# Turning the first rows by products with diag(1/rms), with products of zeros ahead of them and the constants on another DMA queue

### What is the reference?

```python
def rmsnorm(x, w, eps=NORM_EPS):
    xf = x.astype(jnp.float32)
    y = xf * lax.rsqrt(jnp.mean(xf * xf, axis=-1, keepdims=True) + eps)
    return (y * w.astype(jnp.float32)).astype(x.dtype)

def reference(x, norm_w, w_in0, ...):
    h = x                                   # (1, 1024, 1024) float32
    for layer in range(DEPTH):              # DEPTH = 2
        i = layer // 2
        hn = rmsnorm(h, norm_w[layer])
        if layer % 2 == 0:
            h = h + gla_rwkv_mixer(hn, w_in0[i], ...)   # begins with proj = hn @ w_in0[i]
        else:
            h = h + swa_mixer(hn, w_in1[i], ...)
    return rmsnorm(h, final_norm_w)
```

### Which lines change?

Three things change, all in `project0`. The rows are no longer scaled: VectorE writes diag(1/rms) for each tile of rows (ident times the inverted root, 128x128), and TensorE computes rows^T times diag(1/rms) as a float32 matmul where it transposed against ident. In the first pair the four products of tile 0 for the first four banks are issued before tile 1 is scaled. Ahead of the constants' wait TensorE runs 12 float32 products of 128x256 zeros, which wait on one more memset. The three constants are asked for on ScalarE's queue, ahead of its first activation, and VectorE waits for them before the first diag.

```diff
--- before.py
+++ after.py
@@ -318,6 +318,9 @@
             return A0[:, PAIRS - 1, :].rearrange("p (k c) -> p k c", k=KT)
         return (xw if n == at[W0_GLOW] else RAW[:, 1, 0:T]).rearrange("p (k c) -> p k c", k=KT)
 
+    rows_scale = [VT[:, 0, t * P:(t + 1) * P] for t in range(TT)]
+    idle = VT[:, 1, 0:2 * P]
+    WARM = 12
     CAST_HERE = 3
     tile_bank = [PS[0:2], PS[2:4]]
 
@@ -343,9 +346,6 @@
         def _(sp):
             for t in range(TT):
                 sp.dma_start(XR[:, t, :], x[:, t, :]).then_inc(row_in[t], 16)
-                if t == 0:
-                    for dst, src in const_loads:
-                        sp.dma_start(dst[:], src).then_inc(const_in, 16)
                 if t == 1:
                     for n in range(2):
                         sp.dma_start(landing(n), w0t[W0_ORDER[n]]).then_inc(w_in[n], 16)
@@ -395,14 +395,24 @@
         def _(pe):
             def turn_rows(i, ks):
 
+                def turn(j, k):
+
+                    return pe.matmul(PS[4 + (i * KT + k) % 4][:, j * P:(j + 1) * P], XR[:, 2 * i + j, k * P:(k + 1) * P],
+                                     rows_scale[2 * i + j], start=True, stop=True)
+
+                early = 4 if i == 0 else 0
+                if early:
+                    pe.wait_ge(scaled, 1)
+                    for k in range(early):
+                        turn(0, k)
                 pe.wait_ge(scaled, 2 * (i + 1))
                 for k in ks:
                     g = i * KT + k
                     if g >= 4:
                         pe.wait_ge(kept_low, g - 3)
-                    for j in range(2):
-                        last = pe.transpose(PS[4 + g % 4][:, j * P:(j + 1) * P], XR[:, 2 * i + j, k * P:(k + 1) * P], ident[:])
-                    last.then_inc(turned, 1)
+                    if k >= early:
+                        turn(0, k)
+                    turn(1, k).then_inc(turned, 1)
 
             def part(n, i, some=None, quarter=None, low_last=False):
 
@@ -473,6 +483,9 @@
                                          xw[rows, h * HB:(h + 1) * HB], start=True, stop=True)
                 last.then_inc(low_done, 1)
 
+            pe.wait_ge(eps_set, 2)
+            for _ in range(WARM):
+                pe.matmul(PS[0][:, 0:2 * P], idle[:, 0:P], idle, start=True, stop=True)
             pe.wait_ge(const_in, 16 * len(const_loads))
             QUARTERS = TT // 2
             turn_rows(0, range(KT))
@@ -582,7 +595,9 @@
 
         @block.scalar
         def _(act):
-            act.wait_ge(eps_set, 1)
+            for dst, src in const_loads:
+                act.dma_start(dst[:], src).then_inc(const_in, 16)
+            act.wait_ge(eps_set, 2)
             act.activation(sd[:, 0:1], eps, ACT.Sqrt).then_inc(rooted, 1)
             act.wait_ge(rooted, 1)
             def square(t):
@@ -749,17 +764,17 @@
         @block.vector
         def _(dve):
             dve.memset(eps, EPS).then_inc(eps_set, 1)
+            dve.memset(idle, 0.0).then_inc(eps_set, 1)
             def norm(t):
                 dve.wait_ge(rooted, t + 2)
                 dve.reciprocal(rs[:, t:t + 1], sd[:, t:t + 1]).then_inc(inverted, 1)
                 dve.wait_ge(inverted, t + 1)
-                dve.tensor_scalar(XR[:, t, :], XR[:, t, :], rs[:, t:t + 1], None, ALU.mult).then_inc(scaled, 1)
-
+                dve.tensor_scalar(rows_scale[t], ident[:], rs[:, t:t + 1], None, ALU.mult).then_inc(scaled, 1)
+
+            dve.wait_ge(const_in, 16 * len(const_loads))
             norm(0)
             norm(1)
             for i in range(TT // 2):
-                if i == 0:
-                    dve.wait_ge(const_in, 16 * len(const_loads))
                 cols = slice(i * 2 * P, (i + 1) * 2 * P)
                 for k in range(KT):
                     g = i * KT + k
```

### What did one profiled run look like?

How to read it: one execution, slowest core, us unless ns; L and a number is a source line. 1 busy time by engine, 2 the same in 40 slices (tenths; PEclk the granted TensorE clock), 3 DMA queues, 4 the chain that set the end, 5 groups by cost and what they waited for, 6 DMA issues and landing times. The chain is left out here.

```text
span 531.1 us, 12211 instructions; the slowest of 8 cores (524.4 to 531.1 us)
## 1 busy us (share of the span) xinstructions
PE 471.9 (89%) x5128; PEld 393.2 (74%) x5128; DVE 344.9 (65%) x680; ACT 275.8 (52%) x502; POOL 97.6 (18%) x104
## 2 busy tenths in 40 slices
PE   0989989799999999978998999778869998999995
PEld 0779667588787688978878889667756554898983
DVE  2764648893856699987965656447875276484472
ACT  3855966956858437453034555456775333123332
POOL 2301000000001430000013000065574000814501
PEclk9999999989999999989997989969999999999999
DMA  8901122121212321389300000080000096577301
GB/s 217 322 6 33 48 79 79 41 80 40 80 40 80 85 76 39 87 238 237 84 3 4 4 4 4 2 317 4 3 1 2 1 309 246 158 226 254 118 1 41
DMA packets 21831, 49.05 MB, mean 92 GB/s; under 512 B 2096, under 2 KB 13456, under 8 KB 21264
## 3 DMA queue, kind: packets, MB, share of 16 engines
q1 hardware_dynamic: 21776, 48.26, 29.6%
HBM read 47.73 MB, written 0.52 MB: 91 GB/s over the span
## 5 line engine op out<-in xcount | busy, mean ns | idle before, releaser
L242 PE MATMUL ps<-HNH,WH 128*128 128x256 f32 (+2 forms) x208 | 65.0, 335 | 6.5 <-ACT SG L621 3.6
L242 PE MATMUL ps<-HNL,WH 128*128 128x256 f32 (+2 forms) x208 | 63.5, 328 | 0.0
L242 PEld LDWEIGHTS ps<-HNH,WH 128*128 128x128 f32 x208 | 41.0, 197 | 15.0 <-issue 8.1
L962 POOL TENSOR_TENSOR KBG<-BK,G 64x256 f32<-64x256 f32 x60 | 37.4, 643 | 77.5 <-PE ps L1403 76.4
L233 PE MATMUL ps<-HNH,WH 128*128 128x512 f32 (+2 forms) x144 | 49.9, 346 | 0.0
L233 PE MATMUL ps<-HNL,WH 128*128 128x512 f32 (+2 forms) x144 | 48.6, 338 | 0.0
L233 PE MATMUL ps<-HNH,WL 128*128 128x512 f32 (+2 forms) x144 | 48.6, 338 | 0.0
L242 PEld LDWEIGHTS ps<-HNL,WH 128*128 128x128 f32 x208 | 41.2, 198 | 2.8
L245 PE MATMUL ps<-HNH,WL 128*128 128x256 f32 (+2 forms) x208 | 37.4, 323 | 1.0 <-DVE WL L818 1.0
L245 PEld LDWEIGHTS ps<-HNH,WL 128*128 128x128 f32 x208 | 31.5, 194 | 4.2 <-DVE WL L818 1.4
L233 PEld LDWEIGHTS ps<-HNH,WH 128*128 128x128 f32 x144 | 27.7, 192 | 4.6 <-issue 2.0
(11 more groups left out here) (314 smaller groups left out, 1166.4 us busy)
## 6 DMA issues: line engine op xcount, KB each, us to landing
WR<-in_w0t SPq DMA_DIRECT2D x15, 512.0 KB, 4.2
GV<-in_w1t SPq DMA_DIRECT2D x10, 512.0 KB, 5.1
BK<-in_x SPq DMA_DIRECT2D x8, 512.0 KB, 11.7
A<-in_w0t SPq DMA_DIRECT2D x8, 512.0 KB, 4.1
WO<-in_wout SPq DMA_DIRECT2D x1, 4096.0 KB, 14.8
BK<-in_wout SPq DMA_DIRECT2D x1, 4096.0 KB, 22.4
W1B<-in_w1t SPq DMA_DIRECT2D x8, 512.0 KB, 5.2
RAW<-in_w0t SPq DMA_DIRECT2D x6, 512.0 KB, 4.8
```

Source lines behind the costliest of these rows:

```text
L242: pe.matmul(out, ah, b, start=(k == 0 and i == 0), stop=False)
L962: last = pool.tensor_tensor(KBG[d % 2][rows, :, at_half, :], BK[rows, i, :, cols(d)], G[rows, :, d:d + 1].to_broadcast([C, PAIRS, C]), ALU ...
```

### What were the times without the change?

| what | value |
|---|---|
| time, median of 3 runs | 532.27 us (lowest 530.44, highest 580.29) |
| span of the profiled execution, slowest core | 531.1 us (cores 524.4 to 531.1) |
| PE busy, share of the span | 471.9 us, 89% |
| PEld busy | 393.2 us, 74% |
| DVE busy | 344.9 us, 65% |
| ACT busy | 275.8 us, 52% |
| POOL busy | 97.6 us, 18% |
| HBM read | 47.73 MB |

### Did it help?

The edit cost 1.1% of the run time.

The changed kernel took 537.57 us, the median of 4 runs (536.35 to 538.74), where the kernel before took 533.11 us over its 4 runs beside it. The ratio is 1.0112, with a 95% interval of 1.0073 to 1.0151: about 6 us slower, with 3.9 to 8.0 us inside the interval.

The account below looks back on a forecast made before the run. TensorE, starved in the first 50 us for rows, weights and scaled rows, was taken as the bound. A lead of some 4 us by about 32 us, minus 1.3 us for two half turns, left 2.7 us: 529.2 us, range 527.0 to 531.8.

Parts of the forecast that it names:

- its own sum: Whole start: a lead of some 4 us by about 32 us, minus 1.3 us, net some 2.7 us at 50 us.
- the step that failed: Start: first turn at about 9.8 instead of 12.48 us, first product at about 13.2 instead of 15.99, 2.8 us earlier.
- The second rows and the first weight tile land 1.3 us earlier.: Row queue: without three constant loads in front, loads landed at 9.06 and 10.74 us should land about 1.3 us earlier.
- The 128x128 write takes an estimated 0.2 us: VectorE, before the first turn: a 1.56 us scaling becomes a 128x128 write of 0.2 us, by its eighth of the elements.
- VectorE interferes less: First weights: low part done at about 13.1 instead of 14.54 us, a little of it from less interference by VectorE.
- The zeros keep TensorE at its fast pace: TensorE, at the start: zero products remove the slow pace of seven products, about 0.1 us extra each, 0.7 us.
- Each half turn costs 0.65 us more; the waits before the pairs shrink.: Later pairs: eight products 1.75 us against 1.10, last two half turns cost 1.3 us; waits of 0.84 and 1.95 us shrink.
- The rival way to be slower: Turns: products take four times a transpose, adding some 20 us less 5, ending near 545 us; slower by over 2%: 0.03.
- What is saved before should be kept to the end.: Whole kernel: TensorE is busy without a gap from 37.9 to 51 us, so time saved before stays saved.

### Why was the prediction wrong?

The prediction gave 529.2 us (527.0 to 531.8), about 3 us faster (its own sum, 2.7 us off 532.27, gives 529.6); the kernel took 537.57 us, at a ratio of 1.0112 to the kernel before, with an interval of 1.0073 to 1.0151. About 6 us slower, in two parts: TensorE's first projection product starts 3.6 us later (20.08 instead of 16.52 us, medians of the cores), and the stretch behind it up to the last projected part of the start is 2.4 us longer (27.2 instead of 24.7).

**The main cause, of most of the first 3.6 us: VectorE now has to wait for the constants, and then runs into GpSimd.** This is the step that failed. The prediction had the first turn (the transposition of the first two tiles of rows) start at about 9.8 us and the first product at 13.2; on the slowest core they came at 13.05 and 20.06. It counted the constants only as loads that leave the front of the row queue. It did not ask when they land, nor who waits for them. Scaling rows in place needs no constant; writing the diag, ident times 1/rms, does. On ScalarE's queue the last constant, bdones, took 10.5 us to land instead of 4.3, and VectorE's wait for it ended at 11.8 us (median), about 4 us after ScalarE had the first rows' root. By then GpSimd was splitting the first weights: on the slowest core the second diag took 2.32 us instead of 0.29 and ended with GpSimd's instruction. With GpSimd held back until the diags were written the first product stood at 16.47 us and the ratio was 1.0061; with the constants alone put back on SyncE's queue it stood at 17.38 and the ratio was 1.0030 (1.0002 to 1.0058). With constants and zeros moved but the rows scaled and transposed as before the kernel was even faster, 0.9969 (0.9943 to 0.9994), and the first product 1.6 us early (14.91): the late constants did harm only where VectorE waited for them. The products alone, with the constants on SyncE's queue and no zeros, put the first product at 16.88 us, 0.4 us late. Of the distance to the measured 20.08, 4.8 us come only when the products meet the new queue. The Trainium skill, "SBUF — State Buffer", section "SBUF: two separate sides", says of the port pair that VectorE and GpSimd share: it "is an exclusive lock, not a bandwidth split". The trace agrees: on three of the eight cores the first of the two diags was held, 1.91 to 2.16 us, on a fourth 2.29, and on the other four the second, for 2.32, each until 0.1 us behind the end of GpSimd's instruction.

**"The second rows and the first weight tile land 1.3 us earlier."** Half right. The second rows were taken up at 8.78 us instead of 9.89 (medians), 1.1 us earlier, but the first rows at 6.48 instead of 5.15, 1.3 us later, and GpSimd began on the weights at 11.36 instead of 11.55, and the weights, which the forecast had done at 13.1 us, were done at 15.26 on the slowest core. The DMA engines are full from 9 us on (289 GB/s at a share of 1.01), and asking for the constants on another queue took no bytes away. For the constants, the Trainium skill, "DMA: Bandwidth & Descriptors", section "Queues, rings and completion order", says that each DMA engine goes round between the queues it has work for, packet by packet. The trace is in keeping with it: from 3 to 9 us on the slowest core 350 packets of the constants' queue ran beside 354 of the row queue, 0.18 MB beside 1.31 MB. In the kernel before, with all in one queue, 449 packets under 2 KB ran within 2 us, from 4 to 6 us. That one small packet for each large one is why the constants landed late is argued from these counts, since no run here changed the packet size; the counts and the landing times are measured.

**"The 128x128 write takes an estimated 0.2 us" and "VectorE interferes less".** Undisturbed the diag took 0.29 us, a small miss. Beside GpSimd's product it took 2.32, eight times that. The profile of before had the warning: a scaling of 0.75 us took 1.56 us beside GpSimd's cast. The prediction used it as a cost to be removed, not as a sign that a short instruction can be held by a long one.

**"The zeros keep TensorE at its fast pace", 0.7 us gained.** Failed. The zeros ended at 8.8 us on the slowest core; TensorE was idle for 4.2 us, the granted clock fell to 0.50 (1.2 GHz), and 24 passes took 4.92 us. Without the zeros the ratio was the same, 1.0112, and the first passes came 0.21 us apart, as with them. The kernel before ran its first turns at the slow pace too, spaced 0.21 us. With 24 products of zeros, which last into the turns, the clock stayed at 1.00 and the first product came at 18.36 us (ratio 1.0082), 1.1 us sooner after the second diag. The Trainium skill, "TensorE: Matmul & The Clock Gate", section "What's actually happening", gives 1.2 GHz as the state of an idle TensorE; the trace agrees, with 0.50 granted after the idle stretch. The prediction never worked out the time at which the zeros end beside the time at which the turns start.

**"Each half turn costs 0.65 us more; the waits before the pairs shrink."** The right mechanism, with the term mis-sized: this is the second step that failed, 2.4 of the 6 us. A half turn (eight transposes, or eight products of two passes) took 1.70 us to the next product instead of 0.79 to 0.85, so about 0.9 more; the row that the prediction used (1.10 us for eight) included the latency behind the last pass, which the next products overlap. It charged only the last two half turns, 1.3 us; measured, the six behind the first product cost 4.3 us (10.5 instead of 6.2). Of the waits that were to pay for it (0.84, 1.95 and 0.49 us before the three pairs, slowest core) 0.94, 0.61 and none were left, and all that isn't half turns took 16.7 us instead of 18.5: 1.9 us won back, and 2.4 us net lost. The first turn wasn't charged either: at full pace and with undisturbed diags its 32 passes took 4.3 us to the first product, where the 16 transposes had taken 3.5. With products for the first pair only, the stretch was 24.6 us instead of 27.2 and the ratio 1.0056: the doubled passes are 2.5 us of the loss.

**The rival way to be slower** in the prediction was a product at four times the cost of a transpose, ending at 545 us. That did not happen: the passes doubled, as estimated. What was missed is how many of them stand on the path, and who waits for the constants.

**"What is saved before should be kept to the end."** This held within the noise, with the sign turned: TensorE's last mark of the start is 5.85 us late and the kernel ends about 6 us late (3.9 to 8.0).

What stays open: how the 3.6 us divide on each core between the late constants, the collision and the clock, since they feed each other (the later the diag, the longer TensorE is idle, the slower its turns), and the landing of the constants differs by some 0.6 us between executions. The runs bound them, and the parts overlap: the constants' queue is worth 2.7 us at the first product, holding GpSimd back 3.6 us (0.6 us of it an earlier landing, and some of it the clock, which stayed up on four of the eight cores), the clock 1.1 us.

### What carries over to other kernels?

When an operand changes from data to a constant, list who waits for the constant and when it lands; a small load beside a busy queue is not early because it was asked for early. Before an instruction is shortened on VectorE, look at what GpSimd runs at that moment: the short one may be held for the length of the long one, and when it starts can matter more than its size. Products that are to keep TensorE's clock up have to last until close to the real work: here 12 that ended 4 us ahead of it bought nothing, and 24 that ran into it kept the clock up on all eight cores. And doubling the passes of a transpose is only free where the trace shows TensorE idle in front of it for longer than the added passes.

### What did the runs show of the hardware?

Three loads of 211 KB in all, on a queue of their own beside a full one, landed 6.9 to 10.5 us after their issue instead of 3.9 to 4.3 us. From 3 to 9 us the two queues ran nearly the same number of packets, 350 and 354, though those of the one are far smaller.

A VectorE instruction on 128x128 float32 took 0.29 us alone and up to 2.45 us beside GpSimd instructions (of 2.35 us for the product), ending less than 0.1 us behind them.

A float32 product of 128x128 by 128x128 took two passes of TensorE and a transpose of the same block one: eight took 1.70 us and 0.79 to 0.85 us to the next product.

With GpSimd held back, the granted clock stayed at 1.00 on the four cores where TensorE had paused for 2.04 to 2.52 us, and fell on the four with 2.74 to 3.79 us. The length of one pause does not settle it: with the products in the first pair only, the clock stayed up on one core behind a pause of 2.05 us and fell during one of 1.20 us that began 1.1 us later. In the kernel before, the first entry of one core's clock record, a grant of 2.4 GHz, stands at 16.3 us, when TensorE had done nothing but transposes since 13.03 us; its first product stands at 16.43.
